# Input projection on raw rows: the norm's scale applied when results are read, the first column block computed token tile by token tile

## The edit

The transposes read x itself; the row scale is computed once for all four tiles, after the transposed tiles have been read, and is applied by ScalarE when it reads a finished projection bank. The first column block is computed with the token tile as the outer loop and its 8 weight pieces all resident (four more raw, high and low buffers), tile t+1 being transposed between the steps 3 and 4 of tile t. The gain arrives already laid out by partition. The loads of x stand between those of the weight pieces; the first expert's weights are loaded at step 20 in place of 8, since the new buffers use their place. Squares, root and scale now stand ahead of the weight pieces 8 and on; so do the angles on VectorE.

```diff
+        first_raw = place("first_raw", [P, ND - RAW, R], F32, arena + 24 * KiB)
+        first_hi = place("first_hi", [P, ND - RAW, R], F32R, arena + 32 * KiB)
+        first_lo = place("first_lo", [P, ND - RAW, R], F32R, arena + 40 * KiB)
...
-        beside += [(2, ("wT",))]
+        beside += [(9, ("wT",))]
-        early = Banks(bk[2:6], s_earlyf, s_earlyr)
+        early = Banks(bk[4:8], s_earlyf, s_earlyr)
...
+        def slot_user(g):
+            return None if g < ND else g - ND if g < ND + RAW else g - RAW
+        def w_raw_of(g):
+            return first_raw[:, g - RAW, :] if RAW <= g < ND else w_raw[:, g % RAW, :]
...
         def _(sp):
-            for t in range(NT):
+            def load_x(t):
                 sp.dma_start(x[:, t, :], A["x"][0, tokens(t), :]).then_inc(s_x[t], 16)
+            load_x(0)
...
+                if g in (3, 5, 7):
+                    load_x((g - 1) // 2)
-                if g == 8:
+                if g == 20:
+                    wait_step(sp, ND - 1)
                     gate_up(0, 0, s_wgu[0])
                     down(0, 0, s_wd[0])
...
         def _(act):
+            act.dma_start(gmix[:], A["mix_gain_by_row"]).then_inc(s_gmix, 16)
             act.dma_start(const[:], A["constants"]).then_inc(s_const, 16)
-            act.dma_start(gmix[:], A["norm_mix_gain"].rearrange("a (k p) -> p (a k)", p=P),
-                          allow_slow_non_contiguous=True).then_inc(s_gmix, 16)
...
-                    act.activation(dst[:, t, :], main.bank((b, t))[:, :], func
-                                   ).then_inc(main.done((b, t)), 1)
+                    act.activation(dst[:, t, :], main.bank((b, t))[:, :], func,
+                                   scale=stat[:, 2, t:t + 1]).then_inc(main.done((b, t)), 1)
+            for half in range(2):
+                transposed_high("hT", hT_hi, 0, half)
+            act.wait_ge(s_gmix, 16)
+            for g in range(4):
+                w_high(g)
+            for half in range(2):
+                transposed_high("hT", hT_hi, 1, half)
+            for g in range(4, ND):
+                w_high(g)
+            for t in range(2, NT):
+                for half in range(2):
+                    transposed_high("hT", hT_hi, t, half)
             for t in range(NT):
-                act.wait_ge(s_x[t], 16)
                 sum_squares(t, 0, junk[:])
...
+            act.wait_ge(s_ss, NT)
+            deviation(0, slice(0, NT), stat[:, 0], eps)
+            act.wait_ge(s_mixr, 1)
+            for g in range(ND, NSTEP):
                 w_high(g)
-                if g == 6:
+                if g == 9:
+                    rows(KB, qk_row, ACT.Copy)
+                if g == 10:
                     act.wait_ge(s_ang, 1)
                     act.activation(trig[:], ang[:, 0], ACT.Sin).then_inc(s_trig, 1)
...
-            normalise(0)
-            normalise(1)
...
+            for half in range(2):
+                transposed_low("hT", hT_hi, hT_lo, 0, half)
+            dve.wait_ge(s_gmix, 16)
+            for g in range(4):
+                w_low(g)
+            for half in range(2):
+                transposed_low("hT", hT_hi, hT_lo, 1, half)
+            for g in range(4, ND):
+                w_low(g)
+            for t in range(2, NT):
                 for half in range(2):
                     transposed_low("hT", hT_hi, hT_lo, t, half)
+            rstd(0, slice(0, NT), 1).then_inc(s_mixr, 1)
             dve.wait_ge(s_small, SMALL)
+            dve.wait_ge(s_const, 16)
...
-            for g in range(4, NSTEP):
+            for g in range(ND, NSTEP):
                 w_low(g)
-                if g == 6:
+                if g == 12:
                     aux.wait_full(dve, ("wT",))
...
-                    pe.wait_ge(s_h, t + 1)
-                    transposes(item, [hrow[:, t % 2, (4 * half + i) * P:(4 * half + i + 1) * P]
+                    pe.wait_ge(s_x[t], 16)
+                    transposes(item, [x[:, t, (4 * half + i) * P:(4 * half + i + 1) * P]
                                       for i in range(4)])
...
+            for half in range(2):
+                do(("hT", 0, half))
+            for t in range(NT):
+                for g in range(ND):
+                    if g == 4 and t + 1 < NT:
                         for half in range(2):
+                            do(("hT", t + 1, half))
+                    step(g, (t,))
+            todo = [entry for entry in beside if entry[0] >= 0]
+            for g in range(ND, NSTEP + 1):
...
+    arrays["in_mix_gain_by_row"] = np.ascontiguousarray(inputs["norm_mix_gain"].reshape(ND, P).T)
```

More of the change, by code:

```diff
@@ L296, in build @@
         scT = place("scT", [P, 2, H, DH], F32, rows + 68 * KiB)
-        hrow = place("hrow", [P, 2, D], F32, rows + 32 * KiB)
         qk_row = place("qk_row", [P, NT, R], F32, rows + 32 * KiB)
@@ L337, in build @@
         s_raw = [sem(f"w_raw_loaded{i}") for i in range(RAW)]
+        s_first = [sem(f"first_block_raw_loaded{i}") for i in range(ND - RAW)]
         s_whi = sem("w_high_made")
@@ L342, in build @@
         s_sd = sem("deviation_made")
-        s_h = sem("normalised_rows_made")
+        s_mixr = sem("mix_scale_made")
         s_thi = sem("transposed_high_made")
@@ L539, in tokens, with w_hi_of, w_lo_of, wait_raw @@
             return slice(t * P, (t + 1) * P)
+        def slot_user(g):
+            return None if g < ND else g - ND if g < ND + RAW else g - RAW
+        def w_raw_of(g):
+            return first_raw[:, g - RAW, :] if RAW <= g < ND else w_raw[:, g % RAW, :]
+        def w_hi_of(g):
+            return first_hi[:, g - RAW, :] if RAW <= g < ND else w_hi[:, g % RAW, :]
+        def w_lo_of(g):
+            return first_lo[:, g - RAW, :] if RAW <= g < ND else w_lo[:, g % RAW, :]
+        def wait_raw(eng, g):
+            if RAW <= g < ND:
+                eng.wait_ge(s_first[g - RAW], 16)
+            else:
+                eng.wait_ge(s_raw[g % RAW], 16 * (1 if g < RAW else g // RAW))
+        def raw_loaded(g):
+            return s_first[g - RAW] if RAW <= g < ND else s_raw[g % RAW]
         def half_rows(half):
@@ L563, in _ @@
             for g, (b, k) in enumerate(STEPS):
-                if g >= RAW:
-                    sp.wait_ge(s_whi, g - RAW + 1)
-                    sp.wait_ge(s_wlo, g - RAW + 1)
+                if slot_user(g) is not None:
+                    sp.wait_ge(s_whi, slot_user(g) + 1)
+                    sp.wait_ge(s_wlo, slot_user(g) + 1)
                 if b < NB_IN:
@@ L571, in _ @@
                     src = A["w_out"][0, tokens(k), (b - NB_IN) * R:(b - NB_IN + 1) * R]
-                sp.dma_start(w_raw[:, g % RAW, :], src).then_inc(s_raw[g % RAW], 16)
-                if g == 8:
+                sp.dma_start(w_raw_of(g), src).then_inc(raw_loaded(g), 16)
+                if g in (3, 5, 7):
+                    load_x((g - 1) // 2)
+                if g == 20:
+                    wait_step(sp, ND - 1)
                     gate_up(0, 0, s_wgu[0])
@@ L666, in w_high @@
                 b, k = STEPS[g]
[L667 to L672, removed]
+                wait_raw(act, g)
+                if slot_user(g) is not None:
+                    wait_step(act, slot_user(g))
+                    act.wait_ge(s_wlo, slot_user(g) + 1)
+                act.activation(w_hi_of(g), w_raw_of(g), ACT.Copy,
                                scale=gmix[:, k:k + 1] if b < NB_IN else 1.0).then_inc(s_whi, 1)
@@ L683, in transposed_high, with rows @@
                                ACT.Copy).then_inc(s_thi, 1)
-            def rows(b, dst, func):
-                for t in range(NT):
+            def rows(b, dst, func, chunks=range(NT)):
+                for t in chunks:
                     main.wait_full(act, (b, t))
-                    act.activation(dst[:, t, :], main.bank((b, t))[:, :], func
-                                   ).then_inc(main.done((b, t)), 1)
+                    act.activation(dst[:, t, :], main.bank((b, t))[:, :], func,
+                                   scale=stat[:, 2, t:t + 1]).then_inc(main.done((b, t)), 1)
@@ L694, in _ @@
                 sum_squares(t, 0, junk[:])
[L695 to L705, removed]
@@ L706, in _ @@
-            for g in range(2, NSTEP):
+            act.wait_ge(s_ss, NT)
+            deviation(0, slice(0, NT), stat[:, 0], eps)
+            act.wait_ge(s_mixr, 1)
+            for g in range(ND, NSTEP):
                 w_high(g)
-                if g == 6:
+                if g == 9:
+                    rows(KB, qk_row, ACT.Copy)
+                if g == 10:
                     act.wait_ge(s_ang, 1)
                     act.activation(trig[:], ang[:, 0], ACT.Sin).then_inc(s_trig, 1)
[L711 to L715, removed]
+                if g == 19:
+                    act.wait_ge(s_turned, NT)
+                    rows(QB, qk_row, ACT.Copy)
@@ L938, in w_low @@
                 dve.wait_ge(s_whi, g + 1)
```

(22 more changed lines are left out.)

## What the kernel has to compute

```python
def rmsnorm(x, gain):
    y = x32 * lax.rsqrt(jnp.mean(x32 * x32, axis=-1, keepdims=True) + EPS)
    return y * gain

h = rmsnorm(x, norm_mix_gain[l])       # x is 512 x 1024
proj = h @ w_in[l]                     # 1024 x 3072, six column blocks of 512
q, k, v, gate, u, vs = jnp.split(proj, splits, axis=-1)
ret = retention(q, k, v, gate, ...)    # q and k are rotated by sin and cos of the positions
sgu = spatial_gating(gelu(u), gelu(vs), ...)
x = x + concatenate([ret, sgu]) @ w_out[l]
x = x + hierarchical_moe(rmsnorm(x, norm_ffn_gain[l]), ...)
return rmsnorm(x, final_norm_gain)
```

## Baseline

| what | value |
|---|---|
| time, median of 3 runs (lowest, highest) | 554.58 us (553.54, 559.42) |
| span of the profiled execution | 556.1 us |
| TensorE matmul busy | 501.7 us, 90% of the span |
| VectorE, ScalarE busy | 312.8 us, 142.7 us |
| mean granted TensorE clock | 0.951 of full speed |
| 20 to 30 us: TensorE busy, granted clock | 4.69 us, 0.50 |
| 30 to 100 us: TensorE busy, granted clock | 70.0 us, 0.99 to 1.00 |
| high part of a weight piece, ScalarE (L672), mean | 723 ns |
| low part of a weight piece, VectorE (L941), mean | 878 ns |

### Profiler output for the unedited kernel

One profiled execution on the slowest core, in us unless ns is written; L12 is line 12 of the kernel. 1 busy time (PEld: TensorE's weight loads), 2 busy tenths in 40 slices (PEclk: granted clock), 3 DMA queues, 4 the chain that ended last, 5 costly groups with the idle time before them and its releaser, 6 DMA issues.

```text
span 556.1 us, 7079 instructions
## 1 busy us (share of the span) xinstructions
PE 501.7 (90%) x2438; PEld 310.5 (56%) x2438; DVE 312.8 (56%) x746; ACT 142.7 (26%) x247; POOL 73.8 (13%) x73
## 2 busy tenths in 40 slices
PE   2399999999999799964899999999999999999991
PEld 2388888888887688852334444344443444444440
DVE  3653955247846733345446665566655667545556
ACT  6433343444252534280001110011101111010115
POOL 8001635002401200103100000000000000000000
PEclk9599999999999899965799999999999999999997
DMA  8656333222221169694899999999999999994003
GB/s 256 163 182 217 92 95 94 84 81 70 75 77 57 58 201 382 234 371 140 280 358 289 376 377 375 358 368 376 377 369 357 373 376 374 363 358 179 0 2 151
DMA packets 86428, 130.22 MB, mean 234 GB/s; under 512 B 5424, under 2 KB 71120, under 8 KB 82304
## 3 DMA queue, kind: packets, MB, share of 16 engines
q1 hardware_dynamic: 82112, 123.74, 65.2%
q0 software_dynamic: 3104, 5.93, 3.5%
q10 hardware_dynamic: 1184, 0.19, 0.3%
HBM read 129.85 MB, written 4.19 MB: 241 GB/s over the span
## 4 chain that ended last, share of the span: by engine, by line
PE 87%; DVE 5%; DMA 4%; issue 2%; ACT 1%; ACTq 0%; POOLq 0%; DVEq 0%
PE ps_bank L1558 22%; PE ps_bank L1569 12%; PE ps_bank L1586 11%; PE ps_bank L1510 10%; PE ps_bank L1511 10%; PE ps_bank L1512 10%; DMA sb_gmix<-in_norm_mix_gain 4%; PE ps_bank L1551 3%; PE ps_bank L1395 2%; PE ps_bank L1406 2%; PE ps_bank L1477 2%; DVE sb_orow L1109 1%; PE ps_bank L1578 1%; DVE sb_outrow L1387 1%; DMA sb_xs<-hx_rows,sb_row_of 1%
## 5 line engine op out<-in xcount | busy, mean ns | idle before, releaser
L1558 PE MATMUL ps_bank<-sb_wgu,sb_xsT 128*64 128x512 f32 x512 | 127.9, 613 | 0.8 <-issue 0.8
L1306 DVE TENSOR_TENSOR sb_x<-ps_bank,sb_x 128x512 f32<-128x512 f32 x128 | 82.1, 684 | 58.3 <-PE ps_bank L1569 58.3
L1510 PE MATMUL ps_bank<-sb_w_hi,sb_hT_hi 128*128 128x512 f32 x192 | 77.9, 406 | 6.8 <-DVE sb_hT_lo L954 6.8
L941 DVE SCALAR_TENSOR_TENSOR sb_w_lo<-sb_w_raw,sb_gmix,sb_w_hi 128x512 fp32r<-128x512 f32 x48 | 41.7, 878 | 64.5 <-ACT sb_w_hi L672 64.2
L1511 PE MATMUL ps_bank<-sb_w_lo,sb_hT_hi 128*128 128x512 f32 x192 | 75.8, 395 | 0.0
L1512 PE MATMUL ps_bank<-sb_w_hi,sb_hT_lo 128*128 128x512 f32 x192 | 75.7, 394 | 0.0
L1558 PEld LDWEIGHTS ps_bank<-sb_wgu,sb_xsT 128*64 128x64 f32 x512 | 34.4, 138 | 57.3 <-issue 57.0
L1586 PE MATMUL ps_bank<-sb_wd,sb_actT 128*64 128x512 f32 x256 | 60.1, 611 | 3.5 <-issue 3.5
L1569 PE MATMUL ps_bank<-sb_y_hi,sb_spread_to 128*128 128x512 f32 x128 | 57.3, 448 | 0.2 <-DVE sb_x L1306 0.2
L672 ACT ACTIVATE sb_w_hi<-sb_w_raw,sb_gmix 128x512 fp32r<-128x512 f32 x48 | 34.4, 723 | 88.5 <-PE ps_bank L1512 49.2
L1569 PEld LDWEIGHTS ps_bank<-sb_y_hi,sb_spread_to 128*128 128x128 f32 x128 | 24.0, 187 | 53.8 <-issue 36.4
(11 more groups left out here) (184 smaller groups left out, 573.6 us busy)
## 6 DMA issues: line engine op xcount, KB each, us to landing
sb_wgu<-in_w_expert_gate_up SPq DMA_DIRECT2D x32, 1024.0 KB, 11.8
sb_wgu<-in_w_expert_up SPq DMA_DIRECT2D x32, 1024.0 KB, 12.4
sb_wd<-in_w_expert_down SPq DMA_DIRECT2D x32, 1024.0 KB, 11.5
sb_w_raw<-in_w_in SPq DMA_DIRECT2D x48, 256.0 KB, 2.7
sb_w_raw<-in_w_out SPq DMA_DIRECT2D x16, 256.0 KB, 2.9
sb_x<-in_x SPq DMA_DIRECT2D x4, 512.0 KB, 6.5
hx_rows<-sb_hx SPq DMA_DIRECT2D x4, 512.0 KB, 5.3
out<-sb_outrow SPq DMA_DIRECT2D x4, 512.0 KB, 2.7
```

The lines of the kernel that those rows point to most:

```text
L941: ins = dve.scalar_tensor_tensor(dst, raw, gmix[:, k:k + 1], high.bitcast(F32), ALU.mult, ALU.subtract)
L1306: dve.tensor_tensor(to, banks[i % len(banks)][:, :], to, ALU.add).then_inc(sem, 1)
L1510: pe.matmul(dst, high[:, k, tokens(t)], w_hi[:, slot, :], start=first, stop=False)
L1558: ins = pe.matmul(gate_up_bank[half, :], xsT[:, k, half], wgu[slot][:, k].rearrange("p w f -> p (w f)"), start=(k == 0), stop=(k == ND - 1))
```

## Forecast, written ahead of the run

Bound first by the mix vector's 20.39 us transfer, then TensorE; block 0 ending 9.7 us earlier, less about 6 us idle, leaves 3.5 us, less about 2.2 us of half clock: 1.3 to 3.5 us gained, 552.2 us, range 547.5 to 556.5.

## Measured

The kernel now needs 0.89% more time.

| kernel | median, lowest to highest | ratio to before, 95% interval | profiled span |
|---|---|---|---|
| before (19 runs beside the changed kernel) | 555.9 us, 553.54 to 559.42 | 1 | 556.1 us |
| changed | 561.87 us, 559.71 to 563.1 | 1.0089, 1.007 to 1.0108 | 561.3 us |

The medians are of all runs, while ratios and intervals leave out the few in a slower state, and are no quotients of these medians (561.87 against 555.9 would be 1.0107). The change makes the kernel 0.9% slower, about 5 us by the ratio and 6.0 us by the medians; forecast was a gain of 1.3 to 3.5 us. The profiled execution of the changed kernel was the slowest of its 19 (563.1 us).

A forecast was written before the change was run, and what follows sets the result against it.

The forecast's parts named there:

- this gap, at about 6 us: Ahead of step 8: TensorE idles about 6 us until step 8's split weights are ready near 46.4 us.
- The start of the work, 9.8 us: First block: starts when a quarter of x has been transposed and split, about 9.8 us.
- The first token tile's end: Tile 0 of block 0: waits for weights split by ScalarE and VectorE in turn, ending near 21.8 us.
- Three more tiles of 6.1 us each: Rest of block 0: three tiles of 24 matmuls and transposes, about 6.1 us each, ending near 40.2 us.
- The angle work, 6.1 us, in front of step 8, and the scale ready at 39.3: After block 0's last transposes: squares and root until 39.3 us, then 6.1 us of VectorE angles before step 8's weights.
- The clock behind the gap, 2.2 us lost: After the idle ahead of step 8: TensorE may run at half speed again, about 2.2 us lost.
- The rest is unchanged work: Remainder of the kernel: work unchanged, so 1.3 to 3.5 us of gain remain.
- The way to the other side: Early kernel: longer half-speed stretch and tile 0 fed slower by doubled early loads, step 8 about as before: 557 us.

## Looking back

### Why the prediction was wrong

The changed kernel took 561.87 us against 555.9 before (ratio 1.0089, 1.007 to 1.0108). Forecast were 552.2 us and a range of 547.5 to 556.5. The direction was wrong as well as the size.

- **What made the kernel slower, outright:** TensorE stood idle for 5.58 us ahead of step 8, the first step of the second column block, and ran at half speed for 4.6 us behind it. ScalarE's four squares and root (38.3 to 44.6 us) start only when ScalarE has read the last token tile's transposes, VectorE's angles (44.7 to 50.8 us) only behind the row scale, and step 8's low weights behind the angles. With the angles moved into VectorE's idle time ahead of the third tile the gap was 0.51 us and the kernel took 553.31 us (ratio 0.9969); with the squares moved ahead of the third tile in place of the angles, 553.44 us (0.9978). Without the gap the change is no loss. The forecast had this gap, at about 6 us; what it had wrong came ahead of it and pushed the gap back.
- **The start of the work, 9.8 us:** right, 9.90 us. The 20.39 us load of the mix vector is gone. Alone in the old kernel, that layout gave 549.07 us (0.988).
- **The first token tile's end, "near 21.8" us: this is the step that failed.** It came at about 26.5. The sum counted ScalarE, VectorE and the transposes as what feeds this tile, and put waits for the loads of its weight pieces at nothing. In fact the last piece, issued at 5.57 us, landed at 22.2, and ScalarE idled 1.49 and 2.52 us for pieces. The cause is GpSimd's queue: 16 small and broadcast loads, 1.73 MB, shared the DMA engines. With these held until the pieces had landed, ScalarE waited for no piece, the tile ended near 23.3 us, and the kernel took 554.75 us (0.9992), 5.4 us less than the changed one by the ratios. The kernel before also has these loads, but its first step waited for the mix vector until 21.6 us; what they cost there was not run. The Trainium skill, "DMA: Bandwidth & Descriptors", section "Queues, rings and completion order", says that each engine "round-robins between the queue rows it has work for", packet by packet, so a queue of small packets takes its turns beside one of large ones. By that rule the trace agrees, with 247 GB/s from 10 to 20 us where it has 323 once the small loads are gone from the first part, the engines being busy in both. The other 1.4 us, from 21.8 to near 23.3, stand beside matmuls at half speed: in the run with the small loads held most of this tile's matmuls still start 0.43 us apart and not 0.23, which the sum left out too. No run takes that part away.
- **Three more tiles of 6.1 us each:** nearly right, 19.2 us in place of 18.4. The first six matmuls of the second tile still ran at half speed, about 1.1 us.
- **The angle work, 6.1 us, in front of step 8, and the scale ready at 39.3:** the mechanism and lengths were right (6.1 us from cast to last copy), but the scale came at 44.8 and step 8 at 51.51 in place of 46.4. These 5.1 us are the first tile's late end (4.7) and the second tile's slow start (1.1), handed on, less 0.7 us by which the pieces behind them were shorter than forecast.
- **The clock behind the gap, 2.2 us lost:** right in size. The granted clock was 0.69 from 50 to 60 us. With 24 matmuls that nobody reads in the gap it was 1.00 there, with step 8 starting at the same time, and the kernel took 557.78 us (1.0052), 2.1 us less by the ratios. The Trainium skill, "TensorE: Matmul & The Clock Gate", section "What's actually happening", calls the throttled state the default one, from which activity releases the engine. By that rule too the trace agrees: matmuls 0.43 us apart after the gap and 0.23 without it.
- **"The rest is unchanged work":** not quite. 0.45 us of transposes for the gating weights moved from inside the first column block to behind step 8. In the profiles 1.0 us more came in the expert stage, most of it between 255 and 273 us; its cause stays open.
- **The way to the other side** named the right two ingredients, early loads and a longer half-speed stretch, but put them at 557 us together. The late loads alone were worth 5.4 us. It put the slow feed down to the doubled early loads; holding small loads that the change had not added was enough to end it.

The two losses add up: with squares first and small loads held the kernel took 548.34 us (0.9859). That is not told apart from the old order with the mix vector's layout alone (0.988), in which the small loads were not held.

### What to carry to other kernels

When a bound such as one slow load falls, list every transfer that is in flight at the new, earlier time, in all queues, and not only those that the change adds: small loads that were hidden behind the slow one now stand beside the critical one. When a scale is deferred to the readers of a result, follow the chain from its last input to the first instruction that any engine queues behind it in program order; here unrelated work in the same queues (angles, squares) made a gap out of a scale that nobody on TensorE needed yet. And try the smallest part of a change alone first: here the runs show no gain beyond it.

### What the runs showed of the hardware

The granted clock early in the kernel differs from one profile to the next although TensorE's instructions up to there are in the same order. From 20 to 30 us it was 0.56 in the changed kernel, 0.53 with the gap filled, 0.83 with the angles moved and 0.93 with the squares moved. The first token tile ended at 26.5, 26.1, 25.5 and 24.3 us in these four, of which up to 1.0 us is the loads (the matmul that waited for the last pieces starts at 23.79, 23.39, 23.30 and 22.82 us) and the rest the clock. A single profile therefore can't settle an early difference of 1 to 2 us, and the timed medians have to.

The spacing of matmuls is the surer sign of the clock at the start of a profile: from 9.9 to 13.5 us they start 0.43 us apart in the run with the angles moved, while the granted clock of its window from 10 to 20 us reads 1.00.

The half-speed stretch behind an idle gap of one length is not of one length. Behind 5.58 us idle in the changed kernel matmuls were 0.43 us apart for 4.6 us; behind 5.61 us idle with the small loads held, for 2.7 us.

Laying the 4 KB of the mix vector out by partition cut its load from 20.39 us to 3.7 us, and the packets of its queue, with the constants in it, from 1184 to 288 (before, then changed; packets, MB, share):

```profile
q10 hardware_dynamic: 1184, 0.19, 0.3%
```

```profile
q10 hardware_dynamic: 288, 0.19, 0.1%
```

The difference, 896, is 1024 less 128: one packet for each element before, one for each partition after. The Trainium skill, "DMA: Bandwidth & Descriptors", section "Rules for kernel authors", says that a non-contiguous last dimension of a transfer becomes one descriptor for each element; the packet counts agree.
